# RWKV-7 stage of a hybrid decoder: eleven blocks made one, chunk products early, GpSimd left with the inverses

### Which function is being tuned?

```
p_prev = concatenate([prev_row, p[:, :-1]]);  xm = p + (p_prev - p) * mu
r, k, v, xw, xa = split(xm)
w = -softplus(-(w0 + tanh(xw) @ w_up)) - 0.5;  decay = exp(-exp(w))
a = sigmoid(a0 + xa @ a_up)
kk = k * k_k;  kk = kk / max(norm(kk), 1e-12)
k = k * (1 + (a - 1) * k_a)
# for each token, head by head, S is 64 x 64
sa = S @ -kk
S = S * decay + sa outer (kk * a) + v outer k
y = S @ r
```

### What does the change do?

- The eleven steps stand in one `nc.Block()`. `rwkv_step` now returns five functions, one for each engine. There is one set of semaphores that only count up. Each wait adds the count that the earlier steps have made (`n0`). No barrier stands between steps.
- `xb` becomes two buffers. The load of the next block stands in the same step right behind the loads of `IL`, ahead of the wait for the inverses. The next block's normalising moves to the current step, two tiles at a time in the first two chunks. Block 0 is normalised in the prefix stage.
- TensorE's front is reordered: half of `project(0)`, chunk products 0 and 1, the transposes of keys 0 and 1, products 2, values, products 3, transposes 2 and 3, the left merge, the other half of `project(0)`, the merge, the last values. The products use the banks of the state change in place of those of the state read. `LT` has two buffers. Projections alternate banks across steps.
- GpSimd keeps only the inverses. Key gain, gained keys, rated keys and `Z` go to VectorE's list.
- In steps without a chunk block (0 and 1), ScalarE's list puts `previous(5)` ahead of the decay exponentials and `previous(6)` ahead of the key norm.
- The hand-written table load (L174 in the RWKV stage) stands once at the block's start.

The core of the diff (`n0` terms are the new waits; the merge functions hold the code that stood in line before):

```diff
@@ prefix stage, VectorE
                             nc.vector.tensor_copy(Gs[:, u, 512:D], psG[u][1][:, :]).then_inc(v_gs, 1)
+                        dve.wait_ge(d_rb, 16)
+                        for k in range(KT):
+                            nc.vector.scalar_tensor_tensor(xb[:, k, :], xb[:, k, :], ne[:, k:k + 1], rsB[:, FRONT - 1:BLK + FRONT], ALU.mult, ALU.mult)
@@ rwkv_stage
-                sets = [sems_of(c1, *(x + str(y) for x in names.values())) for y in range(2)]
-                for s in range(NPB + 4):
-                    rwkv_step(s, B, Zs[s % 2], Zs[1 - s % 2])
-                for _, clear in sets:
-                    clear()
+                made, clear = sems_of(c1, *names.values())
+                    parts, made_here = rwkv_step(s, B, Z, Counts(**count))
+                with nc.Block() as block:
...
+                        for s in steps:
+                            s.tensor(pe)
...
+                clear()
@@ SyncE
+                if step + 1 < OWNB:
+                    if step:
+                        sp.wait_ge(s_proj, n0.s_proj)
+                    sp.dma_start(B["xb"][(step + 1) % 2], A["xp"][:, :, (step + 1) * BLK + FRONT - 1:(step + 2) * BLK + FRONT]).then_inc(xb_loaded, 16)
+                if i is not None:
+                    sp.wait_ge(p_inv, n0.p_inv + 2 * (INV - 1))
@@ TensorE
+                project(0, FIRST if c is not None else range(KT))
+                if i is not None:
+                    products(0)
+                    if ni > 1:
+                        products(1)
+                    turn_keys(0)
+                    if ni > 1:
+                        turn_keys(1)
+                        products(2)
+                    turn_values(0)
+                    if ni > 1:
+                        products(3)
+                        turn_keys(2)
+                        turn_keys(3)
+                if c is not None:
+                    merge_left()
+                if i is not None:
+                    for x in range(min(4, ni), len(ITEMS)):
+                        products(x)
+                if c is not None:
+                    project(0, LAST)
+                    merge()
+                if i is not None and ni > 1:
+                    turn_values(1)
@@ TensorE, waits of the new functions
+                    if x == 0:
+                        pe.wait_ge(v_z, n0.v_z)
+                        pe.wait_ge(v_zb, n0.v_zb)
+                        pe.wait_ge(v_K, n0.v_K)
+                        pe.wait_ge(v_max, n0.v_max)
+                        pe.wait_ge(v_bv, n0.v_bv)
+                        pe.wait_ge(a_vt, n0.a_vt)
+                    elif x == 1:
+                        pe.wait_ge(v_Sn, n0.v_Sn)
+                    else:
+                        pe.wait_ge(v_A, n0.v_A + x - 1)
@@ ScalarE, steps 0 and 1
+                        pend = [(previous, 1), (previous, 2), (sigmoids, 0), (sigmoids, 1), (previous, 3), (previous, 4), (sigmoids, 2), (sigmoids, 3),
+                                (squared,), (previous, 5), (exps,), (previous, 6), (key_norm,), (previous, 7), (previous, 8)]
@@ VectorE
-                        pend = [(mix, 1), None, (mix, 2), None, None, (mix, 3), None, (mix, 4), None, (sums,), (own_r,), None,
-                                (clamp,), None, (mix, 5), (mix, 6), None, (unit_keys,), None, (keys,), (mix, 7), None, (turn,), (rates,), None, (mix, 8), None]
+                    if c is None:
+                        pend = [(mix, 1), (mix, 2), (mix, 3), (mix, 4), (sums,), (mix, 5), (clamp,), (gains,), (mix, 6), (gained_keys,), (unit_keys,), (rated,), (mix, 7),
+                                (normalise, 0, KT), (keys,), (rates,), (zeds,), (mix, 8), (turn,)]
+                    else:
+                        pend = [(normalise, 0, 2), (mix, 1), None, (normalise, 2, 4), (mix, 2), None, None,
+                                (normalise, 4, 6), (mix, 3), None, (normalise, 6, 8), (mix, 4), None, (sums,), (own_r,), None,
+                                (clamp,), (gains,), None, (mix, 5), (gained_keys,), (mix, 6), None, (unit_keys,), None,
+                                (keys,), (rated,), (mix, 7), None, (rates,), (zeds,), None, (turn,), (mix, 8), None]
+                def gains():
+                    dve.wait_ge(s_ssq, n0.s_ssq + 2)
+                    for u in range(RU):
+                        nc.vector.tensor_scalar(t0[:, :, u, :], aa[:, :, u, :], par[:, u, R_KA:R_KA + 1], B["omm"][:, u, 2:3], ALU.mult, ALU.add).then_inc(v_ga, 1)
+                def gained_keys():
+                    dve.wait_ge(v_ga, n0.v_ga + RU)
+                    nc.vector.tensor_tensor(t0[:], kx[:], t0[:], ALU.mult).then_inc(v_km, 1)
+                def rated():
+                    nc.vector.tensor_tensor(aa[:], t1[:], aa[:], ALU.mult).then_inc(v_ba, 1)
+                def zeds():
+                    nc.vector.tensor_tensor(Zp, t1[:], sg[:], ALU.mult).then_inc(v_z, 1)
```

More of the change, by code:

```diff
@@ L19 @@
+from collections import namedtuple
 from contextlib import ExitStack
@@ L621, in rwkv_step @@
                 Zq = B["Zs"] if c == SAMPLE else B["Zc"][c % 2]
[L622 removed]
+                BKT, VT, L2, XT, LT = (B[x][c % 2] for x in ("BKT", "VT", "L2", "XT", "LT"))
                 MR = B["MR4"] if c == OWNB else B["MR1"]
@@ L857, in _ @@
-                        if e is not None:
-                            if q == 2:
-                                project(1 + 2 * q, FIRST)
-                                if e != SAMPLE:
-                                    square_sums()
-                            project(1 + 2 * q, LAST if q >= 2 else range(KT))
-                        for j in fill_of(2 * q):
-                            gla_project(j)
-                        if e == SAMPLE and q == 2:
-                            square_sums()
@@ new lines, in tensor, with after_projections @@
+                FIRST, LAST = range(KT // 2), range(KT // 2, KT)
+                MOST, REST = range(KT - 2), range(KT - 2, KT)
+                def after_projections(q):
+                    if q < 2:
+                        lora_up(q)
+                    elif q == NCH - 2:
+                        project(JOBS - 2, FIRST)
+                    else:
+                        project(JOBS - 1, REST)
+                project(0, FIRST if c is not None else range(KT))
+                if i is not None:
+                    products(0)
[10 more added lines that the diff above has]
+                        turn_keys(3)
@@ new lines, in tensor @@
+                for j in fill[2 * NCH:]:
+                    gla_project(j)
+                if e is not None and c is None:
+                    for q in range(NCH):
+                        project(1 + 2 * q, LAST if q == NCH - 1 else range(KT))
+                        if q == 2:
+                            square_sums()
+                        project(2 + 2 * q, MOST if q == NCH - 1 else range(KT))
+                        after_projections(q)
+                if e is not None and own_e:
+                    pe.wait_ge(v_q, n0.v_q + 1)
+                    pe.wait_ge(v_max, n0.v_max + 2)
+                    for x in range(2):
+                        nc.tensor.matmul(PQ[x][:, 0:2 * rw], bones, BV[:, 2 * x:2 * x + 2, ro:ro + rw], start=True, stop=True).then_inc(s_bon, 1)
@@ L1247, in gla_main_stage @@
+            return Step(sync, tensor, scalar, vector, gpsimd), made_here
         def gla_main_stage(O, WO):
```

1069 lines of the change are left out of this document (558 added, 511 removed).

### What did one profiled run look like?

How to read it: one execution, slowest core, us unless ns; L and a number is a source line. 1 busy time by engine, 2 the same in 40 slices (tenths; PEclk the granted TensorE clock), 3 DMA queues, 4 the chain that set the end, 5 groups by cost and what they waited for, 6 DMA issues and landing times. The chain is left out here.

```text
span 1101.8 us, 20470 instructions; the slowest of 8 cores (1092.1 to 1101.8 us)
## 1 busy us (share of the span) xinstructions
PE 949.3 (86%) x8566; PEld 720.7 (65%) x8566; DVE 475.5 (43%) x997; ACT 342.0 (31%) x734; POOL 334.9 (30%) x659
## 2 busy tenths in 40 slices
PE   4998999888798997979798797888986898997896
PEld 3554557666676776767586675566764676775775
DVE  1232342333535445362645637332125311799742
ACT  2334322525233242522434233242014202221131
POOL 0000001228467281845828166270710000000003
PEclk9998999989798998989999999998987589998899
DMA  8498010020212112021210133133017285000001
GB/s 263 150 326 300 1 34 1 1 68 1 65 23 59 30 18 71 1 59 30 47 42 14 18 116 79 49 106 78 21 26 241 104 270 222 3 3 6 1 1 39
DMA packets 88928, 82.32 MB, mean 75 GB/s; under 512 B 64610, under 2 KB 81028, under 8 KB 87172
## 3 DMA queue, kind: packets, MB, share of 16 engines
q1 hardware_dynamic: 86388, 72.09, 22.3%
q10 hardware_dynamic: 2448, 8.91, 2.6%
HBM read 74.41 MB, written 6.58 MB: 74 GB/s over the span
## 5 line engine op out<-in xcount | busy, mean ns | idle before, releaser
L718 PE MATMUL bank<-block_lora_state,projection_weights 128*128 128x257 f32 x1008 | 245.2, 395 | 14.7 <-DVE vx L1060 12.6
L718 PEld LDWEIGHTS bank<-block_lora_state,projection_weights 128*128 128x128 f32 x1008 | 191.5, 195 | 51.4 <-DVE vx L1060 14.0
L1227 POOL TENSOR_TENSOR It<-IL,X 128x126 f32<-128x126 f32 (+22 forms) x279 | 105.6, 378 | 191.8 <-DMA IL<-tmp_LX 170.6
L1230 POOL TENSOR_TENSOR X<-X,It 128x126 f32<-128x126 f32 (+22 forms) x279 | 118.1, 423 | 21.9
L944 ACT ACTIVATE tmp<-bank,rpar 128x256 f32<-128x256 f32 x64 | 29.5, 471 | 173.0 <-PE bank L718 172.9
L1758 DVE SCALAR_TENSOR_TENSOR work<-work,ccw 128x256 f32<-128x256 f32 x192 | 76.8, 479 | 0.0
L753 PE MATMUL bank<-Hm,projection_weights 128*128 128x293 f32 (+1 forms) x272 | 73.4, 422 | 1.7 <-ACT work L969 1.0
L290 PE MATMUL bank<-Wkg,xT 128*128 128x272 f32 x224 | 62.4, 436 | 10.2 <-DMA xT<-in_xp 9.3
L1060 DVE SCALAR_TENSOR_TENSOR work<-bank,omm,tmp 128x256 f32<-128x256 f32 x32 | 15.5, 484 | 116.9 <-ACT tmp L944 116.9
L753 PEld LDWEIGHTS bank<-Hm,projection_weights 128*128 128x128 f32 (+1 forms) x272 | 49.8, 188 | 18.7 <-issue 4.3
L290 PEld LDWEIGHTS bank<-Wkg,xT 128*128 128x128 f32 x224 | 45.7, 210 | 23.7 <-DMA xT<-in_xp 9.3
(11 more groups left out here) (313 smaller groups left out, 1583.8 us busy)
## 6 DMA issues: line engine op xcount, KB each, us to landing
projection_weights<-in_w_gla ACTq DMA_DIRECT2D x17, 512.0 KB
Wc<-in_w_odd SPq DMA_DIRECT2D x5, 1536.0 KB, 19.6
block_lora_state<-in_xp SPq DMA_DIRECT2D x7, 1028.0 KB, 5.7
xk<-in_xt SPq DMA_DIRECT2D x6, 1024.0 KB, 10.3
xT<-in_xp SPq DMA_DIRECT2D x6, 1024.0 KB, 12.6
projection_weights<-in_w_rk SPq DMA_DIRECT2D x1, 4608.0 KB, 26.3
IL<-tmp_LX SPq DMA_DIRECT2D x18, 256.0 KB, 3.8
projection_weights<-in_w_odd SPq DMA_DIRECT2D x1, 4608.0 KB, 29.1
```

Source lines behind the costliest of these rows:

```text
L718: mm = nc.tensor.matmul(PJ[j % 2][:, 0:nproj], W[:, j, k * P:(k + 1) * P], rhs[:, k, :], start=(k == 0), stop=(k == KT - 1))
L1227: nc.gpsimd.tensor_tensor(It[:, 0:mc, 0:w], IL[:, j:j + 1, j + 1:INV].to_broadcast([P, mc, w]), X2[:, 0:mc, j:j + 1].to_broadcast([P, mc, ...
L1230: nc.gpsimd.tensor_tensor(X2[:, 0:mc, j + 1:INV], X2[:, 0:mc, j + 1:INV], It[:, 0:mc, 0:w], ALU.add).then_inc(p_inv, 1)
```

### What were the times without the change?

| what | value |
|---|---|
| median of three runs | 1103.44 us |
| the profiled execution | 1103.74 us |
| its span, slowest core (core 5) | 1101.8 us |
| spans of the other cores | 1092.1 to 1101.2 us |
| TensorE busy over the span | 949.3 us (86%) |
| VectorE / ScalarE / GpSimd busy | 475.5 / 342.0 / 334.9 us |

### Faster or slower?

The edit saved 3.8% of the run time.

The changed kernel takes 1064.12 us, the median of four runs (1058.7 to 1076.44), against 1103.29 us for the kernel before, which was run once more. The ratio is 0.9624, 95% interval 0.9581 to 0.9668; like the ratios of the experiments, it is taken over the runs alone in which neither die ran longer at a lower clock (three of these four). Forecast were 1054.0 us and a range of 1043 to 1070. The slowest core of its profiled execution spans 1074.5 us.

The account below looks back on a forecast made before the run. TensorE, busy 86%, was taken as the bound, with idle waits and half clock at step ends and fronts. Gains 0.5 + 11 + 4 x 5.2 + 4.5 + 9.5 + 2 + 1 = 49.3 from 1103.74 gave 1054 us, range 1043 to 1070.

Parts of the forecast that it names:

- First value parts 59 to 60.5 apart: Sign that the forecast is right: successive steps' first value parts on TensorE stand 59 to 60.5 us apart.
- block 0 and the first steps: Block 0's normalising moved to the prefix gains 0.5 us; steps 0 and 1 up to step 2's value part gain 11.
- four steady steps: Each step gains 5.35 us, 2.1 at its end and 3.25 in the front; taken as 5.2, period near 59.6.
- 7 to 8: End of step 7 and front of step 8, with the barrier and the delayed `rates`: 9.5 us gained.
- The 2.5 us barrier and the half clock are inside this figure: Steady step: the 5.2 us gain already includes the barrier and about 2.7 us of rate lost at half clock.
- 232.3 + 48.8 = 281.1: Step 2's front: strips leave near 232.3, the inverse's way takes 48.8 us, so the turn can start at 281.1.
- 0.69 against 0.42: GpSimd's operation beside VectorE's `Sp` copy takes 0.69 us against 0.42, so VectorE costs GpSimd a fraction of itself.
- my 6.5 us: VectorE's added operations during the inverse, 3.3 + 2.0 + 1.2 us; bounds on its lengthening 0 and 6.5, 3.5 taken.
- 5.5, of which 3.5 is taken: Steady step: the inverse may take 5.5 us longer before the turn waits; 3.5 expected, so the cover holds.
- Bound by VectorE keeping eight products: Front of step 8: VectorE keeping eight products (6 us) and copying (1.4) sets its length, 11 to 12 us.
- the inverse did become the bound: Rival: VectorE holds GpSimd for all 6.5 us or more, some six steps 1 to 3 longer: 1060 to 1072; chance 0.17.
- The slower case: Rival: each of an inverse's 62 operations waits 0.27 us, adding 5.8 us in six steps: 1110 us; chance 0.03.

Follow-up runs that it names:

- barriers: Changed kernel with one program block per step again, so all engines meet at each step's end: 1113.18 us, ratio 0.9779, inconclusive as a time; undisturbed spans 1083.0 against 1053.7.
- three_undone: Changed kernel with per-step program blocks, the whole first projection behind the transposes and key products on GpSimd again: 1121.68 us beside 1126.17 for the kernel before.
- pool_keys: Changed kernel with key gains, gained keys, rated keys and z products on GpSimd behind the inversion again: 1101.22 us, ratio 0.9769 to the kernel before.
- strips_first: Changed kernel with block 1 normalised in step 1 behind the kept products and that step's first projection behind the transposes: 1104.3 us beside 1139.58 for the kernel before.
- act_order: Changed kernel with the old order on ScalarE and VectorE in steps 0 and 1: 1102.97 us beside 1139.58 for the kernel before; stretch to step 2 115.9 us.
- second run: The changed kernel as it is, timed again against the kernel before: 1096.69 us, median of seven, beside 1132.79, ratio 0.9657.
- inverse_longer: Changed kernel with six useless GpSimd products (128x256) ahead of each inversion, taking 4.2 us: 1111.45 us beside 1126.17 for the kernel before.
- turn_last: Changed kernel with VectorE turning the inverse's rows behind the bonus products in steps 6, 7 and 8: 1097.7 us beside 1139.58 for the kernel before.

### Why was the prediction right, and where it was not?

The forecast direction, the place (the steady steps) and most of the signs held. TensorE's wait for the block is gone, `Us` is waited for by nothing, the fronts of steps 3 to 6 show no half clock, and the left merge is released by ScalarE after 0.83 us. "First value parts 59 to 60.5 apart" missed: they are 58.2 to 58.6 apart. The sum came near in part by luck: the first steps fell short by 6 us and the steady steps made up 7.

The sum, on core 2 against core 2 (1096.0 to 1049.7, 46.3 less; forecast 49.3):

| term | forecast | measured |
|---|---|---|
| block 0 and the first steps | 11.5 | 5.4 |
| four steady steps | 20.8 | 27.5 |
| 6 to 7 | 4.5 | 6.8 |
| 7 to 8 | 9.5 | 6.0 |
| fronts of 9 and 10 | 2 | -0.5 |
| stage's end | 1 | 1.1 |

The last row is all that follows the first value part of step 10, so it is no measure of the clearing alone.

*Steady steps, too small by 1.7 each.* In the step that I worked out T comes 2.65 earlier (2.1 said), and the front is 13.4 and not 14.1, against 17.25 before: products 0 and 1 take 1.1 together where I counted 0.8 each, a price from a stretch that also held waits. What I gave as one cause was two: barriers and three_undone put 3.0 on the joint end and 3.5 on what stays changed with all three undone, the early products above all, and as long as the joint end is there the `Us` wait is gone without the key products moving. "The 2.5 us barrier and the half clock are inside this figure" was right for the barrier. The half clock does not always come with it: the front behind a joint end ran at 1.00 in barriers, and with half clock at its start in three_undone (0.71 for a row of products).

*The first steps, too large by 6.* This is one of the two largest misses, and the failing step is "232.3 + 48.8 = 281.1": I used a way of the inverse from before, and that of step 4. The strips left 5.3 earlier, at 226.43 on this core (5.5 said, from 237.8 to 232.3 on core 5). But the way took 51.9 us. In step 1 it had taken 46.7, and the growth is the inversion's 5.1, since VectorE does the whole step's wide work in that time. I had taken 3.5 for this in the steady steps and nothing here. So 3.1 of the miss is 51.9 against my 48.8, and another 2.3 stands behind the turn: 12.6 us from its end to the value part, where I counted 10.3. pool_keys shows the cause: without the added operations the inversion is 30.6. strips_first takes 4 us back, 2.3 of them in this way. The order on ScalarE in steps 0 and 1, which I credited with both stalls, is worth nothing in front of this wait (act_order).

The price that I took from 0.69 against 0.42 was near, and its place was wrong. It stands beside a VectorE operation of 128x256 (0.42), and the hold of 0.27 is 0.64 of that. Beside 1024 columns GpSimd's operation is longer by 0.7 to 0.9, some 0.6 to 0.7 of VectorE's 1.2, and it takes nearly as long as VectorE's or longer: 2.27 beside 2.61, 1.32 beside 1.22. The Trainium skill (SBUF — State Buffer, Who interferes with whom) states this as an exclusive lock; the trace agrees, operation by operation: the held one ends 0.1 to 0.3 us behind VectorE's, wide or narrow. What I had wrong is which operations count. Of my 6.5 us in the steady step the normalising and the gains fall inside the inversion, and `gained_keys` mostly just behind it (in step 4 it meets the last operation, 1.14 us). The gains, with one input in SBUF, hold nothing, and a normalising pair holds one operation by 0.2 or none. So the inversion went from 30.5 to 31.4 on average (31.0 in the second run), while in step 1 seven operations were held, two before, and it grew by 5.1.

*The inverse's slack.* "5.5, of which 3.5 is taken" left 2; inverse_longer shows about 1. The net was near, the terms were not: 0.5 to 0.9 by the hold, 1.7 by a slower read-back of the strips (9.4 to 11.1 us from store to inversion), whose cause stays open since it is not the load, and 1.2 because the step is 58.4 us long and not the 59.6 that I counted with.

*Step 7 to 8.* "Bound by VectorE keeping eight products" named the engine rightly and the place wrongly. The kept products follow TensorE; what VectorE delays is the start, by the turn ahead of the bonus. From T to the value part the front of step 8 takes 19.5 us, where I had 11 to 12, and 20.2 before on this core: of the 6.0 gained, 5.3 lie ahead of T, so the 6.0 itself is in part luck. What was missing is the pause of 3.18 and the half clock behind it, 1.7 us in this front. turn_last won 3.4 us; that this is about the 3.5 that I was short is no proof that nothing else was missed.

*The distance to the median.* The median, 1064.12, is 10 us above the forecast, and the sum on core 2 explains 3.0. Core 2 gained more than most: by the median over the undisturbed cores the span went down by 41.0 (1096.8 to 1055.8) in the first runs and by 45.8 (1099.5 to 1053.7) in the second. The 0.81 level is not the rest, as I thought when I expected the second run: it shows in one of the four runs (1076.44). The median lies between 1062.55 and 1065.7, where no core has a mean clock under 0.940. Their slowest cores span 1060.7 and 1063.9, while the undisturbed cores have 1055.8 in the median: the slowest of eight is 5 to 8 us longer, where it was 5.0 before (1101.8 against a median of 1096.8). What makes one core longer is in part half clock at other places: in the profiled execution core 6 has 13.7 us of it around the front of step 8, and takes 69.3 us from 7 to 8. The rest stays open.

The rivals: the inverse did become the bound, in step 1 only. The slower case, 0.27 us for each of 62 operations, did not occur; the hold follows the length of VectorE's operation.

### What carries over to other kernels?

Price each move by what is waited for after it: with the joint end in place two of this change's parts were worth 0.4 us a step together, and without it 1 us each. A price for two engines getting in each other's way goes by the length of the operation that holds and by its number of SBUF inputs, and it has to be charged in each step for the operations that really fall inside. And look at each wait also for the clock: a pause at the start of a front cost as much by the half clock behind it (1.7 us) as by itself (1.5).

### What did the hardware show?

A third level of TensorE's clock. No core of the kernel before showed it in its profiled execution. In that of the changed kernel cores 4 and 5 were granted 0.81 for 159 and 156 us, cores 0 and 1 for 156 and 152 us later, the others not at all; it came on neighbours (0 and 1, 2 and 3, 4 and 5, 6 and 7) at a time. A core that met it was 15 to 25 us longer than core 2 (1064.4 to 1074.5 against 1049.7). In the later sessions it struck far oftener, in the changed kernel and its variants by the traces, and in the kernel before by all appearance: 25 of its 29 executions had their slowest core above 1115 us, where its undisturbed cores take 1099.5, at mean clocks down to 0.82; of these runs only times and mean clocks are on record. Since the metric is the slowest core, each run pays for its worst pair. The Trainium skill (TensorE: Matmul & The Clock Gate, Seeing it yourself) names 13/16 as a third state under load that takes a whole die. The level agrees with the trace's 0.81; the reach does not, as here two cores of a die had it and the other two did not. In the second run all four cores of one die had it together, from 36 to 196 us. The two cores of a pair met it within 0.2 us of each other each time. Whether a denser kernel meets it more often was not tried by itself; the sessions differ too much between chips to read it from these runs.
